# Hybrid decoder layer on eight cores: four w_in blocks by direct products at the start, with VectorE's first steps, PSUM banks and mixer loads rearranged

## What was changed

In the first half of FFN 1, blocks 0 to 3 are multiplied directly and 18 go by Strassen-Winograd; the other two Strassen-Winograd halves keep two and 20. The direct blocks run first over the first 512 tokens, then over the second 512, and the w_in blocks 2 and 3 are issued ahead of x tiles 4 to 7; the w_out loads start later. On VectorE the sums of x and of the first block stand later in its order. The reciprocals of min(position, w) are computed for the first 16 positions in one instruction; GpSimd fills the rest with constants. sP4 and sP7 take turns in three PSUM banks (2, 3, 7), sP1 and sP2 both use bank 6. Each ScalarE step that waited for all of the tiles of the stage before waits for the one that it overwrites. The folding of attention weights is placed earlier, and the four mixer loads stand 12 us apart in the plan instead of 1.

```diff
-DJ = 2
-NQ = JC - DJ
 STRASSEN = ((0, 0), (0, 1), (1, 1))
-GU = 2 * DJ * STEP + QUAD * (NQ - 1) + 8.8 * PROD
-HT = GU + 16 * YT
+DJ = {(0, 0): 4, (0, 1): 2, (1, 1): 2}
+NQ = {ph: JC - dj for ph, dj in DJ.items()}
+GU = {ph: 2 * DJ[ph] * STEP + QUAD * (NQ[ph] - 1) + 8.8 * PROD for ph in STRASSEN}
+BASE = [sum(NQ[ph] for ph in STRASSEN[:n]) for n in range(4)]
+HT = [GU[0, half] + 16 * YT for half in range(2)]
 PACE = dict(lead=16.285, win=59.866, tile0=59.814, ltile=23.86, a1=10.26, atile1=10.84, atile2=12.449, f2=35.115, step2=4.386)
 FX = (-39.509, -32.848, -19.161, -7.683)
 WI2 = (-82.147, -71.659, -52.121, -60.301)
-M0 = F1 + 2 * HT - PACE["lead"]
+F1E = F1 + HT[0] + HT[1]
+M0 = F1E - PACE["lead"]
...
 def t_x(tt):
     if tt < 8:
-        return (0.0, 1.0, 5.0, 6.0, 9.2, 9.6, 15.2, 15.6)[tt]
+        return (0.0, 1.0, 5.0, 6.0, 13.0, 13.6, 15.6, 16.0)[tt]
     return F1 + 118.0 + 9.0 * (tt - 8)
 
 
 
-FIRST = ((0, 0, 2.5), (0, 1, 7.0), (1, 0, 8.0), (1, 1, 10.0), (2, 0, 15.0), (3, 0, 17.0), (2, 1, 23.0), (3, 1, 24.0))
+FIRST = ((0, 0, 2.5), (0, 1, 7.0), (1, 0, 8.0), (1, 1, 9.0), (2, 0, 10.0), (2, 1, 11.0), (3, 0, 12.0), (3, 1, 12.5),
+         (4, 0, 14.5), (4, 1, 17.0), (5, 0, 19.0), (5, 1, 20.5), (6, 0, 22.0), (6, 1, 23.5), (7, 0, 25.0), (7, 1, 26.5))
+FIRST_AT = (5.8, 8.3, 11.1, 13.2, 15.8, 18.5, 31.5, 36.0)
...
-    if s < 4 and (f, half) in STRASSEN[1:]:
-        return s % 2, 1 - s // 2
+    if (f, half) in STRASSEN:
+        dj = DJ[f, half]
+        return s % dj, s // dj if f + half == 0 else 1 - s // dj
...
 def t_prep(p):
-    return F1 + 180.0 + 4.0 * min(p, 13) + 2.9 * max(p - 13, 0)
+    return F1 + 174.0 + 3.6 * min(p, 13) + 2.7 * max(p - 13, 0)
...
                 for name in QSLOT:
-                    bank = (0 if name in ("sP6", "sP5", "sP3") else 6 if name in ("sP1", "sP2") else 2) + q % 2
+                    bank = q % 2 if name in ("sP6", "sP5", "sP3") else 6 if name in ("sP1", "sP2") else (2, 3, 7)[q % 3]
...
-                    e.wait_ge(sem("f0_wi1" if j else "f0_wi0b"), 16)
+                    e.wait_ge(sem(f"f0_wi{j}" if j else "f0_wi0b"), 16)
...
-                at = ((5.5, 6.7, 7.9, 9.1), (9.0, 10.2, 11.4, 14.4), (5.2, 7.6, 8.8, 10.0))[ph]
+                at = ((5.5, 6.7, 7.9, 11.0), (9.0, 10.2, 11.4, 14.4), (5.2, 7.6, 8.8, 10.0))[ph]
...
-                    n = 4 * (NQ * ph + q)
-                    first = (t_half(f, half) + (10.3, 12.6, 11.2)[ph]) if q == 0 else t_quad(f, half, q - 1, 3.3)
+                    n = 4 * (BASE[ph] + q)
+                    first = (t_half(f, half) + (25.0, 12.6, 11.2)[ph]) if q == 0 else t_quad(f, half, q - 1, 3.3)
...
-        def stage_free(e, ph):
+        def stage_free(e, ph, b):
 
             if ph == 0:
-                e.wait_ge(sem("x_cast"), 4)
+                e.wait_ge(sem("x_cast"), b + 1)
             else:
-                for b in (1, 2, 3):
-                    e.wait_ge(sem(f"z_store{b}"), 16 * (2 if ph == 1 else 14))
+                e.wait_ge(sem(f"z_store{b}"), 16 * (2 if ph == 1 else 14))
                 if ph == 1:
-                    e.wait_ge(sem("ln_nb"), 8)
+                    e.wait_ge(sem("ln_nb"), 5 + b)
...
-                    yield (-100.0, -98.0, -81.5, -79.5)[ld] if f == 0 else F2 + WI2[ld]
+                    yield (-100.0, -98.0, -97.9, -97.8)[ld] if f == 0 else F2 + WI2[ld]
...
-                    yield F1 + 12.0 + 5.0 * j
+                    yield F1 + 26.0 + 4.8 * j
...
+            for g2, w in enumerate(POOL_W):
+                e.memset(rcw[:, g2, 16:128], 1.0 / w).then_inc(sem("rcw_fill"), 1)
             e.wait_ge(sem("konst"), 16)
-            e.wait_ge(sem("rcw"), 8)
+            e.wait_ge(sem("rcw"), 5)
+            e.wait_ge(sem("rcw_fill"), 4)
...
-                e.tensor_scalar_min(rcw[:, g2, :], iotf, float(w)).then_inc(sem("rcw"), 1)
-                e.wait_ge(sem("rcw"), 2 * g2 + 1)
-                e.reciprocal(rcw[:, g2, :], rcw[:, g2, :]).then_inc(sem("rcw"), 1)
+                e.tensor_scalar_min(rcw[:, g2, 0:16], iotf[:, 0:16], float(w)).then_inc(sem("rcw"), 1)
+            yield F1 + 38.0
+            e.wait_ge(sem("rcw"), 4)
+            e.reciprocal(rcw[:, :, 0:16], rcw[:, :, 0:16]).then_inc(sem("rcw"), 1)
...
-                yield t_prep(len(PREP)) + 4.0 + n
+                yield t_prep(len(PREP)) + 4.0 + 12.0 * n
```

More of the change, by code:

```diff
@@ L99, in t_early @@
 def t_early(f, half):
-    return t_quad(f, half, NQ - 1, 7.0)
+    return t_quad(f, half, NQ[f, half] - 1, 7.0)
 def t_ffn(f, half, s):
-    assert s < 4 or (f, half) not in STRASSEN
+    assert (f, half) not in STRASSEN or s < 2 * DJ[f, half]
+    if (f, half) == (0, 0):
+        return FIRST_AT[s]
     if f == 0:
-        return F1 + HT * half + (STEP * s if half or s > 3 else (-5.0, -2.4, 11.0, 11.8)[s])
+        return F1 + HT[0] + STEP * s
     if half:
@@ L211, in last_use @@
 def last_use(f, half, j):
-    return max(s for s in range(4 if (f, half) in STRASSEN else 44) if step(f, half, s)[0] == j)
+    return max(s for s in range(2 * DJ[f, half] if (f, half) in STRASSEN else 44) if step(f, half, s)[0] == j)
 PROJ_AT = dict(f=(0.922, 8.689, 8.227, 7.889), i=(13.675, 22.59, 23.323, 20.219), q=(33.534, 31.608, 34.035, 34.056),
@@ L260, in bank_table @@
         for half in range(2):
[L261 removed]
+            for s in range(2 * DJ[f, half] if (f, half) in STRASSEN else 44):
                 plan.append((t_ffn(f, half, s), s % 2, ("gate", f, half, s)))
                 plan.append((t_ffn(f, half, s) + STEP / 2, 2 + s % 2, ("up", f, half, s)))
[L264 removed]
+            for q in range(NQ[f, half] if (f, half) in STRASSEN else 0):
                 for name in QSLOT:
[L266 removed]
+                    bank = q % 2 if name in ("sP6", "sP5", "sP3") else 6 if name in ("sP1", "sP2") else (2, 3, 7)[q % 3]
                     plan.append((t_sprod(f, half, q, name), bank, (name, f, half, q)))
@@ L871, in ffn_a_pe @@
             for half in range(2):
-                for s in range(4 if (f, half) == (0, 0) else 0, 4 if (f, half) in STRASSEN else 44):
+                if (f, half) == (0, 0):
+                    continue
+                for s in range(2 * DJ[f, half] if (f, half) in STRASSEN else 44):
                     j, tg = step(f, half, s)
@@ L906, in ffn_first_pe @@
             for s, c, at in FIRST[1:]:
-                tg, j = s // 2, s % 2
+                j, tg = step(0, 0, s)
                 t0 = tg * TG + c * 256
@@ L924, in ffn_silu_act @@
             for half in range(2):
-                for s in range(4 if (f, half) in STRASSEN else 44):
+                for s in range(2 * DJ[f, half] if (f, half) in STRASSEN else 44):
                     yield t_ffn(f, half, s) + 1.9
@@ L986, in s_xsums_dve @@
                 if ph:
-                    for s in range(2):
+                    for s in range(DJ[f, half]):
                         for part in ("gate", "up"):
@@ L1004, in s_wsums_dve @@
             for ph, (f, half) in enumerate(STRASSEN):
-                for q in range(NQ):
-                    ld = half * JC + DJ + q
+                for q in range(NQ[f, half]):
+                    ld = half * JC + DJ[f, half] + q
                     w = wi[ld % 4]
@@ L1107, in s_u4_act @@
                     if q >= 2:
-                        e.wait_ge(sem("s_h1"), NQ * ph + q - 1)
-                    elif q == 1:
-                        e.wait_ge(free(("up", f, half, 3)), after(("up", f, half, 3)))
+                        e.wait_ge(sem("s_h1"), BASE[ph] + q - 1)
+                    elif q == 0:
+                        stage_free(e, ph, 3)
+                    else:
+                        e.wait_ge(free(("up", f, half, 2 * DJ[f, half] - 1)), after(("up", f, half, 2 * DJ[f, half] - 1)))
                     e.activation(u4(q), ps(key), AF.Identity).then_inc(free(key), 1)
@@ L1119, in s_gate_act @@
                     e.wait_ge(full(key), after(key))
+                    if q == 0:
+                        stage_free(e, ph, 1)
                     if q >= 3:
-                        e.wait_ge(sem("s_h0"), NQ * ph + q - 2)
+                        e.wait_ge(sem("s_h0"), BASE[ph] + q - 2)
                     e.activation(r1(q), ps(key), AF.Silu).then_inc(free(key), 1)
@@ L1131, in s_gate_late_act @@
                     if q:
-                        e.wait_ge(sem("s_h1"), NQ * ph + q)
+                        e.wait_ge(sem("s_h1"), BASE[ph] + q)
                     else:
-                        e.wait_ge(free(("up", f, half, 2)), after(("up", f, half, 2)))
+                        e.wait_ge(free(("up", f, half, 2 * DJ[f, half] - 2)), after(("up", f, half, 2 * DJ[f, half] - 2)))
                     e.activation(sg[0], ps(key), AF.Silu).then_inc(free(key), 1)
@@ L1147, in s_c21_dve @@
             for f, half in STRASSEN:
-                for q in range(NQ):
-                    yield t_quad(f, half, q, 13.2 if q < NQ - 1 else 10.8)
+                for q in range(NQ[f, half]):
```

(27 more changed lines are left out.)

52 lines of the change are left out of this document (26 added, 26 removed).

## The program it belongs to

```python
def layer(x, mem):
    h = layernorm(ALPHA * x + 0.5 * swiglu(x, w_ffn1_in, w_ffn1_out))      # (silu(gate) * up) @ w_out
    h = layernorm(ALPHA * h + parallel_mixer(h, ...))   # HGRN2 scan heads and causal pooling, one projection in, one out
    h = layernorm(ALPHA * h + memory_attention(h, mem, wq, wk, wv, wo))    # 4 heads, 256 memory tokens
    return layernorm(ALPHA * h + 0.5 * swiglu(h, w_ffn2_in, w_ffn2_out))
```

## Where the time went without the edit

| what | value |
|---|---|
| timed executions | 1372.93, 1294.78 and 1382.8 us (median 1372.93) |
| profiled execution | 1305.53 us |
| its slowest core (7): span | 1304.0 us |
| spans of the eight cores | 1279.4 to 1304.0 us |
| TensorE busy in the span | 1233.8 us (95%) |
| VectorE / ScalarE / GpSimd busy | 875.0 / 471.4 / 286.8 us |
| TensorE busy from 0 to 110 us | 89.48 us |
| TensorE busy from 110 to 240 us | 128.74 us |
| mean granted clock of core 7, 440 to 480 us | 0.91 (cores 0 to 5: 0.96) |

### One profiled run, no edit

How to read it: one execution, slowest core, us unless ns; L and a number is a source line. 1 busy time by engine, 2 the same in 40 slices (tenths; PEclk the granted TensorE clock), 3 DMA queues, 4 the chain that set the end, 5 groups by cost and what they waited for, 6 DMA issues and landing times.

```text
span 1304.0 us, 22585 instructions; the slowest of 8 cores (1279.4 to 1304.0 us)
## 1 busy us (share of the span) xinstructions
PE 1233.8 (95%) x6303; PEld 585.1 (45%) x6303; DVE 875.0 (67%) x1355; ACT 471.4 (36%) x981; POOL 286.8 (22%) x471
## 2 busy tenths in 40 slices
PE   5899999999999989999998989998989999999995
PEld 4444444555454434444444444443434444444442
DVE  2767656466555656488887898764666686777786
ACT  1444511145554004545363544332211233544221
POOL 2442221000000102132323342221311242000042
PEclk9999999999999989999999999998999999999998
DMA  8678999577894895543568698899997233555231
GB/s 156 111 133 144 157 217 184 137 144 136 160 165 133 151 211 116 143 110 98 125 175 228 153 178 204 173 148 176 171 194 148 50 129 81 82 83 91 70 123 72
DMA packets 124901, 184.59 MB, mean 142 GB/s; under 512 B 79472, under 2 KB 83568, under 8 KB 122224
## 3 DMA queue, kind: packets, MB, share of 16 engines
q0 software_dynamic: 25920, 89.21, 40.0%
q1 hardware_dynamic: 98576, 92.89, 28.4%
q10 hardware_dynamic: 288, 1.05, 0.2%
HBM read 202.45 MB, written 39.39 MB: 185 GB/s over the span
## 4 chain that ended last, share of the span: by engine, by line
PE 74%; DMA 9%; DVE 7%; issue 5%; ACT 2%; POOL 1%; DVEq 0%; ACTq 0%; POOLq 0%; SPq 0%
PE ps L568 31%; PE ps L1065 25%; PE ps L1191 10%; PE ps L1309 6%; DMA arena<-wf_in 5%; DMA arena<-arena 2%; DMA arena<-x 1%; PE ps L576 1%; DVE arena L1787 1%; PE ps L918 1%; DVE arena L789 1%; DMA out<-arena 1%; DVE arena L679 1%; DVE arena L719 1%; DMA arena<-resid 0%
## 5 line engine op out<-in xcount | busy, mean ns | idle before, releaser
L568 PE MATMUL ps<-arena 128*128 128x512 bf16 (+2 forms) x2624 | 542.1, 363 | 22.3 <-DMA arena<-wf_in 10.3
L1065 PE MATMUL ps<-arena 128*128 128x512 bf16 x1680 | 375.4, 381 | 9.9 <-DVE arena L1153 5.0
L568 PEld LDWEIGHTS ps<-arena 128*128 128x128 bf16 x2624 | 248.0, 98 | 298.7 <-issue 34.6
L1065 PEld LDWEIGHTS ps<-arena 128*128 128x128 bf16 x1680 | 164.3, 98 | 206.1 <-issue 18.5
L1191 PE MATMUL ps<-arena 128*128 128x512 bf16 x704 | 157.8, 383 | 4.5 <-DVE arena L679 4.5
L1425 POOL DMA_DIRECT2D arena<-wf_in x87 | 47.4, 545 | 418.4 <-PE ps L1065 250.3
L1309 PE MATMUL ps<-arena 128*128 128x512 bf16 (+1 forms) x627 | 134.0, 375 | 0.6 <-DVE arena L1346 0.6
L784 DVE SCALAR_TENSOR_TENSOR arena<-arena 128x1024 f32<-128x1024 f32 x63 | 80.8, 1282 | 48.3 <-POOL arena L745 48.3
L1191 PEld LDWEIGHTS ps<-arena 128*128 128x128 bf16 x704 | 69.0, 99 | 87.0 <-issue 8.9
L679 DVE SCALAR_TENSOR_TENSOR arena<-arena,ps 128x512 f32<-128x512 f32 x96 | 65.5, 682 | 51.3 <-PE ps L1191 40.6
L1309 PEld LDWEIGHTS ps<-arena 128*128 128x128 bf16 x627 | 61.0, 98 | 73.3 <-issue 2.5
(11 more groups left out here) (162 smaller groups left out, 1186.0 us busy)
## 6 DMA issues: line engine op xcount, KB each, us to landing
arena<-wf_in POOLq DMA_DIRECT2D x87, 512.0 KB, 7.2
resid<-arena SPq DMA_DIRECT2D x48, 512.0 KB, 5.6
arena<-resid SPq DMA_DIRECT2D x48, 512.0 KB, 4.5
arena<-wf_out POOLq DMA_DIRECT2D x44, 256.0 KB, 10.1
arena<-x SPq DMA_DIRECT2D x18, 512.0 KB, 6.0
out<-arena SPq DMA_DIRECT2D x15, 512.0 KB, 2.6
arena<-lngb POOLq DMA_DIRECT2D x12, 512.0 KB, 7.5
arena<-wmi POOLq DMA_DIRECT2D x4, 1024.0 KB, 24.4
```

Source lines behind the costliest of these rows:

```text
L568: ins = e.matmul(out, l, r, start=(i == 0), stop=(i == n - 1))
L1065: ins = e.matmul(ps(key), left[:, k, :], right[:, k, :], start=(k == 0 and name in ("sP1", "sP7")), stop=(k == 3), skip_group_check=True)
```

## Expected

The prediction took TensorE as the bound, busy for 1233.8 of 1304.0 us. About 4 us from the opening and 5 to 6 us from the mixer weights, about 10 us, took about 1297 to 1287 us, within 1275 to 1300.

## Measured

Slower: a run takes 1.8% more time than it did.

The changed kernel is slower: timed executions of 1311.28 to 1320.84 us (median 1315.22), against 1291.24 and 1294.78 us for the kernel before. The ratio is 1.0183, with a 95% interval of 1.0122 to 1.0244. Against those medians the changed kernel is 1.0% and 1.3% slower, so that it is slower is clear, and by how much is less so.

The account below looks back on a forecast made before the run.

Parts of the forecast that it names:

- The opening: Up to 110 us: 7 of 9.8 us of TensorE waits gone, about 1 us from the clock; net about 4 us won.
- all new waits: In the opening, 2 us back, since two w_in blocks now go ahead of the second four x tiles.
- The two more direct blocks: In the first half of FFN 1, 8 more matmuls at 0.22 us, costing 1.8 us.
- The mixer loads: Around TensorE's 4.5 us residual wait and the slower clock after it: loads spread out and issued earlier free 5 to 6 us.
- The bank shared by sP1 and sP2: Strongest way to slower: each sP1 waits for the preceding sP2's SiLU, 0.3 us in 58 blocks, 17 us, giving 1304 us.
- the third bank: The third PSUM bank gives VectorE slack that a full TensorE can't use: 0 us.
- The sum: Opening and mixer weights together win about 10 us in the slowest core.

## Review

### Why the prediction was wrong

**The main cause.** The change planned the folding of the attention weights 6 us and more earlier, together with a first half of FFN 1 that is 1.8 us longer in the plan. On the chip this put a 1024 KB weight load (wqT), and the loads that follow it in its queue, 0.9 us ahead of the DMA transpose of the first half's last token tile, not 12 us behind it. The transpose landed after 25.0 to 38.9 us and not after about 4; VectorE stood still for it, and TensorE waited 12.6 to 26.4 us, 18.8 us in the mean of eight cores and none in the kernel before. With one wait added to the changed kernel, which holds the wqT load until the transpose has landed, TensorE's wait was gone on every core and the ratio to the kernel before was 0.9942 (0.9902 to 0.9982), against 1.0183. wqT itself lands within 11.7 us, and the transpose then still stands beside two w_in blocks and wv; how its time divides among these loads is not shown.

**The step that failed** was the one that issues the mixer loads earlier: the prediction took the earlier folding as a mere means to that, at no price, and asked of the changed kernel only what it does to the waits that the old trace shows. It never asked which transfers the folding products release, or what stands beside them: the old trace shows the transpose at 258.10 us and the wqT load at 270.38 us on core 4, and the diff moves the folding by about that distance. It shows the price as well: on the same core a transpose issued at 202.21 us, with the loads of wk and wqT of 195 us under way, landed after 12.3 us. In the plan, the store that folding product 13 releases moves from 246.5 to 235.3, and the transpose from 233.7 to 235.4, which turns the order round by 0.1. The planned earlier folding alone leaves the transpose ahead and made the old kernel faster (ratio 0.9909); for the stall it takes the longer first half as well.

**The store alone was not the cause.** The same folding product releases a k2s store that stood 0.6 us ahead of the transpose in SyncE's queue. With the store put behind the transpose, the wait was 7.1 us in the mean and not 18.8, and the ratio 0.9993; but with the load held and the store still ahead, the transpose took 4.5 to 4.8 us. The store lengthens the transpose only while the loads are under way.

**The opening** was forecast to win 4 us net, and won nothing that can be seen: the first output product came at 163.7 us before and at 164.5 us after (mean of the cores), while three more kernels with the old opening had 164.9 to 165.1 us and three with the changed one 164.2 to 166.3 us. The waits for VectorE's combining and direct steps, 2.7 to 4.6 and 2.6 us, did go but for 0.3 us. They were not waits for the sums, as the forecast read them, but for a PSUM bank that VectorE empties in these steps, which stood in its order behind the sums and the reciprocals. Counted too low were the waits that came. x tiles 5 and 7 are now transposed on TensorE right ahead of the products that need them, with nothing between, so TensorE waits twice for ScalarE's copy of 1.02 us, 2.8 us in all on every core; and it waits 1.3 to 3.4 us for a w_in block at the Strassen products. The forecast had 2 us for all new waits. The two more direct blocks come on top, by its estimate with 1.8 us.

**The mixer loads**, spread out and issued earlier, were forecast to win 5 to 6 us, and the output products of the second half did win 6.7 us (91.1 to 84.4 us). But the mechanism was named only in half. With the loads 12 us apart in the plan and nothing else changed, the time did not move (0.9985, 0.9951 to 1.0020), since two cores waited 7.8 and 8.9 us and the slowest core decides. With the folding alone planned earlier, and the loads still together, the products took 84.4 to 85.2 us on every core. What goes with the gain in every run is where the loads begin. In the kernels with the old folding plan the first load comes 17 to 24 us behind the first of these products, and they take 85.2 to 105.5 us; with the folding earlier it comes 0.8 us ahead, in the changed kernel 2.8 to 4.3 us ahead, and they take 84.3 to 85.2 us. The changed kernel's last load still comes 33.5 us behind the first product, and costs nothing there:

```profile
L1694 POOL DMA_DIRECT2D arena<-wmi x4: 530/586/626, 437.4 to 473.9; - x4
```

These are its four loads on core 4, whose first product of this kind comes at 440.4 us.

**The bank shared by sP1 and sP2** was the named way to slower, by a wait of 0.3 us in each of 58 blocks. It cost nothing visible: with the load held, TensorE on three cores is busy for 140.00 of the 140 us from 260 to 400 us, in the middle of these products. That the third bank is worth 0, as forecast, was not tested by itself.

**The sum.** With the stall removed the changed kernel ends 0.6% under the old one, about 7.5 us of 1299, near the 10 us of the forecast. But that is the mixer's gain with an opening that gives nothing, and not the two gains that were added up, so that the two numbers are close is in part luck. The missing term is about twice the forecast's whole sum: the second half's output products began 22.4 us late, and at 411.4 us, 2.5 us late, with the load held. The size of the whole loss is less sure than its cause, since the ratio 1.0183 rests on two executions of the kernel before that were shorter than nearly all later ones; against the medians of those the changed kernel's 1315.22 us is 1.0% to 1.3% more.

Why a transpose suffers so much is shown in size, not in mechanism. From 265 to 285 us on core 4 of the changed kernel the queue of GpSimd's loads had 116.4% of the engines' time in its packets (a share over 100 means that packets overlap), SyncE's and ScalarE's 11.1%:

```profile
q0 software_dynamic: 467, 2.38, 116.4%
q1 hardware_dynamic: 1127, 0.52, 11.1%
```

The columns are packets, MB and share; a packet of the loads carries about 5 KB (2.38 MB / 467), one of the other queue under 0.5 KB (0.52 / 1127). Worked out from the same rows (share x 16 engines x 20 us / packets), an estimate, one of the loads' packets takes 0.80 us of an engine and one of the others 0.03 us. By the page "DMA: Bandwidth & Descriptors" of the Trainium skill, in "Queues, rings and completion order", each DMA engine takes the queues that have work in turn, a packet at a time. By that rule a stream of small packets gets little of a shared engine. These rows agree in that, but not in count: strict turns between two queues that both always have work would give equal numbers, and here they are 467 and 1127. No run here changed the packet size.

### What to carry to other kernels

When a change moves a stream of background work, list what each of its steps releases (loads, stores) and look in the old trace for the transfers on the critical path that lie within the distance moved: a small DMA transpose that was 12 us ahead of a large load cost up to 26 us when it came 0.9 us behind it. A load with no hurry can be made to wait for such a transpose; here that took one wait on a semaphore, and the kernel took 1291.13 us and not 1315.22, on another chip. A wait removed on six of eight cores is worth nothing if it grows on the other two, so waits are to be read on every core.

### What the runs showed of the hardware

- A DMA transpose of one tile (128 x 1024 bf16), the last of the first half, landed after 3.1 to 5.1 us where no 1024 KB load was under way, and after 3.1 to 7.0 us where wqT was issued 1.1 us behind it. With wqT issued 0.6 us ahead of it, and more loads behind wqT, it landed after 15.6 to 26.4 us; with a 512 KB store 0.6 us ahead as well, after 25.0 to 38.9 us in the changed kernel and 15.6 to 36.0 us in the old one with the order turned round.
- In the kernel before, a transpose issued 6.9 us behind a load of wqT that took 18.1 us to land (core 4) landed after 12.3 us, and issuing it held SyncE's queue for 8.07 us.
- Issuing the transpose of that last tile held SyncE's queue for 11.1 to 22.0 us with the load and the store ahead of it, for 1.2 to 1.5 us with the load alone ahead, and for 1.9 to 2.0 us with the store alone ahead.
- A store of k2s issued 0.6 us ahead of a transpose, with no such load under way, left the transpose at 4.5 to 4.8 us.
- After 26.4 us of waiting TensorE's granted clock stood at 0.50 and was 1.00 again in the stretch from 310 us; the work from 305.6 to 310 us ran at the lower level.
